# Hybrid decoder layer on eight cores: attention sums in four copies, foreign input in 28 pieces, convolutions one group later

**Profile.** The page is one execution under the profiler, slowest core; times in us unless marked ns, Lnnn a source line. Parts: engine busy times, 40 slices in busy tenths (PEclk is TensorE's granted clock), DMA queues, the critical chain, the costliest instruction groups (busy, mean ns, idle before and its releaser), DMA issues.

```text
span 1207.8 us, 21800 instructions; the slowest of 8 cores (1196.9 to 1207.8 us)
## 1 busy us (share of the span) xinstructions
PE 1100.8 (91%) x8030; PEld 674.5 (56%) x8042; DVE 580.2 (48%) x1377; ACT 298.8 (25%) x442; POOL 102.0 (8%) x196
## 2 busy tenths in 40 slices
PE   2697999999999997798777899999999999999995
PEld 1354556886666764466444556666666666654442
DVE  5572453426644267767777743333333333314433
ACT  3441133431111243344434321111111111102111
POOL 2010101110211100000000001011011010000000
PEclk9898999999999998899899989999999999999998
DMA  8937857643755532202232215063473482263442
GB/s 255 212 46 158 145 117 140 116 73 73 143 106 103 129 57 54 55 15 62 56 71 36 36 35 105 2 105 55 86 140 60 81 133 42 37 175 139 157 161 102
DMA packets 49359, 116.93 MB, mean 97 GB/s; under 512 B 5472, under 2 KB 11872, under 8 KB 45920
## 3 DMA queue, kind: packets, MB, share of 16 engines
q0 software_dynamic: 27648, 62.93, 32.2%
q1 hardware_dynamic: 21312, 52.35, 14.2%
q10 hardware_dynamic: 288, 0.18, 0.0%
HBM read 161.76 MB, written 16.58 MB: 148 GB/s over the span
## 4 chain that ended last, share of the span: by engine, by line
PE 78%; DVE 12%; issue 4%; ACT 3%; DMA 2%; DVEq 1%; SPq 0%; ACTq 0%
PE ps L1271 20%; PE ps L815 10%; PE ps L1323 10%; PE ps L769 9%; PE ps L648 9%; PE ps L1281 5%; PE ps L1275 5%; PE ps L692 3%; PE ps L921 2%; PE ps L1018 2%; DVE zoz L967 1%; DVE r L955 1%; PE ps L898 1%; DMA r<-usc 1%; DVE r L944 1%
## 5 line engine op out<-in xcount | busy, mean ns | idle before, releaser
L1271 PE MATMUL ps<-hTo,wring 128*128 128x384 bf16 x1536 | 258.2, 327 | 0.0
L1271 PEld LDWEIGHTS ps<-hTo,wring 128*128 128x128 bf16 x1536 | 150.6, 98 | 99.9 <-issue 1.0
L164 POOL DMA_DIRECT2D wring<-wp x176 | 93.4, 547 | 862.5 <-PE ps L1271 243.9
L648 PE MATMUL ps<-hTo,wring 128*128 128x384 bf16 x768 | 131.9, 334 | 9.9 <-ACT hTo L544 4.2
L769 PE MATMUL ps<-wring,hTo 128*128 128x256 bf16 x1152 | 137.1, 274 | 1.2 <-PE ps L898 1.2
L1288 ACT ACTIVATE zoz<-zoz 128x384 f32<-128x384 f32 x96 | 50.0, 522 | 317.3 <-DVE zoz L1286 317.3
L815 PE MATMUL ps<-hTo,wring 128*128 128x384 bf16 x768 | 125.0, 326 | 0.0
L769 PEld LDWEIGHTS ps<-wring,hTo 128*128 128x128 bf16 x1152 | 109.4, 98 | 21.8 <-issue 8.1
L904 ACT ACTIVATE r<-ps 128x1024 bf16<-128x1024 f32 (+2 forms) x104 | 93.2, 905 | 94.1 <-PE ps L898 72.4
L1286 DVE TENSOR_TENSOR zoz<-ps,R 128x384 f32<-128x384 f32 x96 | 53.5, 558 | 129.7 <-PE ps L1271 129.7
L648 PEld LDWEIGHTS ps<-hTo,wring 128*128 128x128 bf16 x768 | 75.9, 100 | 64.0 <-issue 17.9
(11 more groups left out here) (115 smaller groups left out, 1044.1 us busy)
## 6 DMA issues: line engine op xcount, KB each, us to landing
wring<-wp POOLq DMA_DIRECT2D x176, 256.0 KB, 7.2
r<-usc SPq DMA_DIRECT2D x32, 295.2 KB, 5.9
hTo<-xr SPq DMA_DIRECT2D x9, 1024.0 KB, 6.4
out<-hTo SPq DMA_DIRECT2D x18, 512.0 KB, 3.3
r<-xf SPq DMA_DIRECT2D x11, 768.0 KB, 9.0
r<-wop POOLq DMA_DIRECT2D x4, 1024.0 KB, 13.8
zoz<-wop POOLq DMA_DIRECT2D x4, 1024.0 KB, 15.0
r<-wout POOLq DMA_DIRECT2D x4, 1024.0 KB, 20.7
```

Of the source, the lines that this page charges most:

```text
L164: eng.dma_start(out=it[1][0], in_=it[1][1]).then_inc(self.dsem[it[2]], 16)
L648: t.op('pe', lambda e, dc=dc, x=x: e.matmul(bank(2 * par + x, n), lhsT=w[:, dc, 128 * x:128 * x + 128], rhs=hTo[:, dc, c:c + n], start=(dc ...
L1271: t.op('pe', lambda e, dc=dc, k=k, w=w, o=o, cs=cs, c0=c0, n=n: e.matmul(o[k], lhsT=w[:, dc, cs], rhs=hTo[:, dc, HALO + c0:HALO + c0 + n], ...
```

**Starting point.**

- time, median of 3 runs: 1209.65 us (1208.23 to 1210.04)
- profiled execution, its own time: 1209.35 us
- its span, slowest core (core 4, first half): 1207.8 us
- spans of cores 0, 2, 4, 6 (first half): 1207.8, 1205.1, 1207.8, 1205.3 us
- spans of cores 1, 3, 5, 7 (second half): 1200.4, 1202.4, 1196.9, 1198.6 us
- PE busy, core 4: 1100.8 us, 91%
- DVE busy, core 4: 580.2 us, 48%
- ACT busy, core 4: 298.8 us, 25%
- PE's wait for the first convolution's input, core 4 and core 3: 6.8 us on each
- GLU products of one unit, core 4 and core 3: 5.2 us, 4.4 us
- granted TensorE clock, cores: 0.966 to 0.976

**Task.**

```python
h = rms_norm(x, norm_pre_w)                       # x: (4, 2048, 2048)
proj = h @ w_in                                   # 2048 x 11264
q, k, v, z_a, u_glu, z_c, ga, gc = jnp.split(proj, split_points, axis=-1)
# branch A: 8 heads, two softmax maps per head, value width 128
q, k = partial_rotary(q), partial_rotary(k)
o = diff_attention(q, k, v, lam)                  # (softmax1 - lam * softmax2) @ v, causal
o = rms_norm(o, subln_w) * (1.0 - lam_init)
y_attn = (o * silu(z_a)) @ w_o_attn
# branch B: GLU, causal depthwise convolution of width 31, LayerNorm, swish
u = u_glu[..., :D_CONV] * sigmoid(u_glu[..., D_CONV:])   # with b_glu
u = layer_norm(causal_depthwise_conv(u, w_dw, b_dw), ln_g, ln_b)
y_conv = (silu(u) * silu(z_c)) @ w_pw2 + b_pw2
out = (sigmoid(ga) * y_attn + sigmoid(gc) * y_conv) @ w_out
x = x + rms_norm(out, norm_post_w)
```

**Change tried.** Sums of attention: four buffers `accs` in place of two, so that late arithmetic is forced out only when it is four slots old; in the first half ScalarE makes the copy out of PSUM, and ScalarE also makes all evictions of V (half of them before); one product `t0s` for both tiles of a slot in place of two. Foreign input of the second half: 28 pieces of 160 columns in four buffers of their own in place of 16 of 280 in three, one to a unit through the GLU and the za units; the norm factors of the foreign rows are made after the za units, in one go. The convolutions among the GLU units come after the third unit of each group of three in place of the second.

```diff
-            self.xtg = ((0, 280), (280, 280), (560, 280), (840, 280))
+            self.xtg = tuple((160 * k, 160) for k in range(7))
...
+    So_end = m.at
     u4 = m.bf(4 * NU).rearrange("p (j n) -> p j n", j=4)
-    xq_at = m.at
     wdg = [m.bf(1024).rearrange("p (k n) -> p k n", k=32) for k in range(2)]
-    dgx = [m.f32(128) for k in range(9)]
     ysq = m.f32(FM)
-    mq = Bump(r1, xq_at)
+    md = Bump(r1)
+    dgx = [md.f32(128) for k in range(9)] if NX else []
+    mq = Bump(r1, So_end)
...
-    Rx = m.f32(NX) if NX else None
+    rx_at = m.at
+    xso = [m.f32(4 * 160).rearrange("p (a n) -> p a n", a=4) for k in range(4)] if NX else []
+    Rx = Bump(r1, rx_at).f32(NX) if NX else None
...
-    accs = [m.f32(520)[:, 0:516].rearrange("p (b c n) -> p b c n", b=2, c=2) for k in range(2)]
-    t0s = [m.f32(128) for k in range(2)]
+    accs = [m.f32(520)[:, 0:516].rearrange("p (b c n) -> p b c n", b=2, c=2) for k in range(4)]
+    t0s = m.f32(256).rearrange("p (b n) -> p b n", b=2)
...
-                if vcnt[0] % 2:
+                if half == 0 or vcnt[0] % 2:
                     t.op('act', lambda e, sv=sv, dv=dv, rc=rc: e.activation(out=dv, in_=sv, func=AF.Copy, scale=rc),
...
-        while late and late[0][0] <= fk - 2:
+        while late and late[0][0] <= fk - 4:
             run_late(1)
-        ac, an = accs[fk % 2][:, 0:nq], ('accs', fk % 2)
+        ac, an = accs[fk % 4][:, 0:nq], ('accs', fk % 4)
...
-        t.op('dve', lambda e: e.tensor_copy(out=ac, in_=src), reads=[('ps', 4 + b) for b in range(nq)], writes=[an])
+        if half == 0:
+            t.op('act', lambda e: e.activation(out=ac, in_=src, func=AF.Copy), reads=[('ps', 4 + b) for b in range(nq)], writes=[an])
+        else:
+            t.op('dve', lambda e: e.tensor_copy(out=ac, in_=src), reads=[('ps', 4 + b) for b in range(nq)], writes=[an])
...
+             lambda: t.op('dve', lambda e: e.tensor_tensor(out=t0s[:, 0:nq, :], in0=ac[:, :, 0, 0:128], in1=rs[:, :, 0:1].to_broadcast([128, nq, 128]), op=ALU.mult),
+                          reads=[an, ('rs', fk)], writes=['t0s'])]
         for sub in range(nq):
...
-            f += [lambda sub=sub: t.op('dve', lambda e: e.tensor_scalar(out=t0s[sub], in0=ac[:, sub, 0, 0:128], scalar1=rs[:, sub, 0:1],
-                                                                        scalar2=None, op0=ALU.mult),
-                                       reads=[an, ('rs', fk)], writes=[('t0s', sub)]),
...
     if NX:
-        t.handover([('xs', 7)], [('xso', k) for k in range(3)])
         wait_for('sp', [('xs', 2)])
-        for i in range(3):
+        for i in range(4):
             xt_load(i)
...
     for n, (cc, g) in enumerate((cc, g) for cc in range(3, 8) for g in range(3)):
         glu_mm(cc, g)
-        if n % 3 == 1:
+        if n % 3 == 2:
             next_conv()
         glu_ev(cc, g)
-        for _ in range(2 if n in (2, 5, 8) else 1):
-            if NX and nx[0] <= NP:
-                oth_run()
+        if NX:
+            oth_run()
...
-    if NX:
-        oth_sums()
...
         if n in (3, 8, 13):
             next_conv()
-        if NX and n == 14:
-            oth_factors()
-        if NX and n == 15:
-            oth_spread()
         za_unit(g, u, zb)
+        if NX and nx[0] <= NP:
+            oth_run()
+            if n == 3:
+                oth_run()
...
+    if NX:
+        oth_sums()
+        t.handover([('So', k) for k in range(3)] + [('Sx', k) for k in range(8)], [('dgx', k) for k in range(9)])
+        t.handover([('xso', k) for k in range(4)], [('Rx', k) for k in range(3)])
+        oth_factors()
+        oth_spread()
     t.handover(phase1, kqbuf)
     cs_load(0)
     stats()
```

More of the change, by code:

```diff
@@ L450, in program @@
     xsq = [v.rearrange("p (a n) -> p a n", a=4) for v in xsq]
-    mi = Bump(zoz_a)
-    xso = [mi.f32(4 * 280).rearrange("p (a n) -> p a n", a=4) for k in range(3)] if NX else []
     me = Bump(hTo_a)
@@ L535, in xt_load @@
         c, n = H.xtg[g]
-        t.dma('sp', xso[idx % 3], piece(NH, c, n, q, idx), writes=[('xso', idx % 3)], key=('xso', idx % 3))
+        t.dma('sp', xso[idx % 4], piece(NH, c, n, q, idx), writes=[('xso', idx % 4)], key=('xso', idx % 4))
     def x_half(xv, nm, q, n, dst, hn):
@@ L572, in oth_half @@
         c, n = H.xtg[k]
-        xv, nm = xso[idx % 3], ('xso', idx % 3)
+        xv, nm = xso[idx % 4], ('xso', idx % 4)
         x_half(xv, nm, q, n, hTx[:, 4 * q:4 * q + 4, c:c + n], ('hTx', k, q))
@@ L579, in oth_sum @@
         c, n = H.xtg[k]
-        x_sum(xso[idx % 3], ('xso', idx % 3), q, Sx[:, c:c + n], ('Sx', k))
+        x_sum(xso[idx % 4], ('xso', idx % 4), q, Sx[:, c:c + n], ('Sx', k))
     def halo_copy():
         t.op('dve', lambda e: e.tensor_copy(out=hTx[:, :, NX - 32:NX], in_=hTo[:, :, 0:32]), reads=[('hTo', 0, q) for q in range(4)],
-             writes=[('hTx', 4, q) for q in range(4)])
-        t.op('dve', lambda e: e.tensor_copy(out=Sx[:, NX - 32:NX], in_=So[:, 0:32]), reads=[('So', 0)], writes=[('Sx', 4)])
+             writes=[('hTx', 7, q) for q in range(4)])
+        t.op('dve', lambda e: e.tensor_copy(out=Sx[:, NX - 32:NX], in_=So[:, 0:32]), reads=[('So', 0)], writes=[('Sx', 7)])
     own_res = [('hTo', g, q) for g in range(3) for q in range(4)]
-    oth_res = [('hTx', k, q) for k in range(5) for q in range(4)] if NX else []
+    oth_res = [('hTx', k, q) for k in range(8) for q in range(4)] if NX else []
     own_r = [('R1', g) for g in range(3)]
@@ L620, in oth_sums @@
     def oth_sums():
-        sum_cols([Sx[:, 128 * i:128 * i + 128] for i in range(9)], [('Sx', k) for k in range(5)])
+        sum_cols([Sx[:, 128 * i:128 * i + 128] for i in range(9)], [('Sx', k) for k in range(8)])
         rsqrt(rcol[:, 0:9], bank(6, 9), 9, 1024.0 / D, 1e-6, [('ps', 6)], ['rcolx'])
@@ L943, in finalize @@
         src = ps[:, 2048:2048 + 512 * nq].rearrange("p (b c n) -> p b c n", b=nq, c=2)[:, :, :, 0:129]
-        t.op('dve', lambda e: e.tensor_copy(out=ac, in_=src), reads=[('ps', 4 + b) for b in range(nq)], writes=[an])
+        if half == 0:
+            t.op('act', lambda e: e.activation(out=ac, in_=src, func=AF.Copy), reads=[('ps', 4 + b) for b in range(nq)], writes=[an])
+        else:
+            t.op('dve', lambda e: e.tensor_copy(out=ac, in_=src), reads=[('ps', 4 + b) for b in range(nq)], writes=[an])
         f = [lambda: t.op('dve', lambda e: e.reciprocal(out=rs, in_=ac[:, :, :, 128]), reads=[an, 'small'], writes=[('rs', fk)]),
              lambda: t.op('dve', lambda e: e.tensor_scalar(out=rs[:, :, 1], in0=rs[:, :, 1], scalar1=neglam, scalar2=None, op0=ALU.mult),
-                          reads=[('rs', fk), 'neglam'], writes=[('rs', fk)])]
+                          reads=[('rs', fk), 'neglam'], writes=[('rs', fk)]),
+             lambda: t.op('dve', lambda e: e.tensor_tensor(out=t0s[:, 0:nq, :], in0=ac[:, :, 0, 0:128], in1=rs[:, :, 0:1].to_broadcast([128, nq, 128]), op=ALU.mult),
+                          reads=[an, ('rs', fk)], writes=['t0s'])]
         for sub in range(nq):
@@ L951, in finalize @@
             on = ('osb', h % 2, i)
-            f += [lambda sub=sub: t.op('dve', lambda e: e.tensor_scalar(out=t0s[sub], in0=ac[:, sub, 0, 0:128], scalar1=rs[:, sub, 0:1],
-                                                                        scalar2=None, op0=ALU.mult),
-                                       reads=[an, ('rs', fk)], writes=[('t0s', sub)]),
-                  lambda sub=sub, oi=oi, on=on: t.op('dve', lambda e: e.scalar_tensor_tensor(
-                      out=oi, in0=ac[:, sub, 1, 0:128], scalar=rs[:, sub, 1:2], in1=t0s[sub], op0=ALU.mult, op1=ALU.add),
-                      reads=[an, ('rs', fk), ('t0s', sub)], writes=[on]),
+            f += [lambda sub=sub, oi=oi, on=on: t.op('dve', lambda e: e.scalar_tensor_tensor(
+                      out=oi, in0=ac[:, sub, 1, 0:128], scalar=rs[:, sub, 1:2], in1=t0s[:, sub, :], op0=ALU.mult, op1=ALU.add),
+                      reads=[an, ('rs', fk), 't0s'], writes=[on]),
                   lambda sub=sub, oi=oi, on=on, i=i: t.op('dve', lambda e: e.scalar_tensor_tensor(
-                      out=t0s[sub], in0=oi, scalar=1.0, in1=oi, op0=ALU.mult, op1=ALU.mult, accum_out=ssqh[:, h, i:i + 1]),
-                      reads=[on, 'small'], writes=[('t0s', sub), ('ssqh', h, i)])]
+                      out=t0s[:, sub, :], in0=oi, scalar=1.0, in1=oi, op0=ALU.mult, op1=ALU.mult, accum_out=ssqh[:, h, i:i + 1]),
+                      reads=[on, 'small'], writes=['t0s', ('ssqh', h, i)])]
         late.extend((fk, x) for x in f)
@@ L1091, in program @@
     t.handover([('xs', k) for k in range(7)], all_s1 + all_s2 + [('yT', cc, g) for cc in range(8) for g in range(NG)])
-    t.handover([('xsq', k) for k in range(2)], [('wdg', 0), ('wdg', 1), 'ysq'] + [('dgx', k) for k in range(9)])
+    t.handover([('xsq', k) for k in range(2)], [('wdg', 0), ('wdg', 1), 'ysq'] + [('u4', i) for i in range(4)])
     glu_mm(0, 2)
@@ L1111, in oth_run @@
             oth_sum(nx[0] - 1)
```

(31 more changed lines are left out.)

**Predicted.** TensorE bounds both programs and only its waits can shrink: first half 1208 - 22 - 5 - 5 = 1176 us, second half 1202 - 13 - 4 - 5 + 6 = 1186 us. The slower sets 1187 us with launch, range 1176 to 1200.

**After the run.** The edit saved 1.7% of the run time.

The changed kernel takes 1188.11 us (median of 3 runs, 1188.02 to 1191.4) against 1209.65 us: a ratio of 0.983, 95% interval 0.9815 to 0.9846.

| | before | after |
|---|---|---|
| spans of the first half's cores 0, 2, 4, 6 | 1207.8, 1205.1, 1207.8, 1205.3 us | 1186.5, 1177.6, 1179.4, 1177.8 us |
| spans of the second half's cores 1, 3, 5, 7 | 1200.4, 1202.4, 1196.9, 1198.6 us | 1179.0, 1177.3, 1178.7, 1178.4 us |
| first half, first GLU product to the statistics (median of 4 cores) | 251.1 us | 245.5 us |
| first half, attention stage up to the gates (median) | 267.2 us | 246.8 us |
| second half, first GLU product to the statistics (median) | 244.1 us | 229.6 us |

A forecast was written before the change was run, and what follows sets the result against it.

The forecast's parts named there:

- The copy, 22 us of waits: First half, attention: copying the sums on ScalarE, with four buffers, takes 22 of 26 us of waits off TensorE.
- The z units, 5 us: First half, z units of the convolution branch: a lighter VectorE queue gives back some 5 us of TensorE's waits.
- The first half's convolutions, 5 us: First half, first convolution: one more GLU unit (5.2 us) ahead hides about 5 of its 6.8 us wait for shifted input.
- The second half, 16 us: Second half's cores: 1202 - 13 - 4 - 5 + 6 = 1186 us, so this half would set the end.
- the gain of the pieces: Second half, GLU units: smaller foreign pieces, one to a unit, take 13 of 17.7 us of eviction waits off.
- that of the later convolutions: Second half, first convolution: its 6.8 us wait shrinks by a unit of 4.4 us, counted as 4 us.
- the sums' copy: Second half, attention: about 5 of TensorE's 7.2 us wait for the copy of the sums go.
- The chain for the foreign rows' factors: Second half, between z and K units: with nothing for TensorE beside it, the chain costs about 6.5 us.
- The strongest other side: Second half: 17.7 us stay, foreign pieces among z units add some 10 us, bubble 6.5 us; about 1213 us; slower: 0.05.

**Why the prediction was right, and where its sum was not.**

The forecast of 1187 us met 1188.11 us, a gain of 1.7% (ratio 0.983); that is clear of noise but under 2%, as the forecast itself was (1.9%), so the chance of 0.92 for "faster" went further than its own number if that means 2% or more. The main cause of the measured gain: in the first half, whose cores set the time, the copy of the attention sums out of PSUM left VectorE's queue for ScalarE's. TensorE's waits for it fell by 22.5 us, and with the copy alone put back on VectorE in the first half the kernel took 1205.32 and 1206.81 us. That the time could follow to 1188 us took the second half as well, whose cores ended at 1197 to 1202 us: it got 21 us shorter (medians of the profiled executions), 14.5 of them ahead of the LayerNorm statistics, where the later convolutions or the smaller foreign pieces bring nearly all of it, either of them alone.

**The copy, 22 us of waits: right in its wait and its mechanism, by luck in the time.** The copy on ScalarE and four buffers in place of two were to take 22 of 26 us off TensorE. Its waits for the copy fell from 26.2 to 3.7 us on core 4, and the attention stage from 267.2 to 246.8 us (medians of the first half's four cores). But the waits for the exponentials grew, so TensorE's time without work in the stage fell by 14.6 us only (49.6 to 35.0, medians); the other 5.4 us are busy time, 217.5 to 212.1 us for the same products, on core 4 at a granted clock of 0.97 for 0.94. The forecast had held that the gain can only come from waits. With four buffers but the copy back on VectorE, the stage took 263.5 to 266.6 us and the waits came back at 24.3 us; with ScalarE's copy and two buffers it took 248.5 to 250.4 us. So the engine is worth some 18 us and the buffers some 2 us at most, within the spread of the cores. I had put the gain down to both. It is mainly the place in the queue, not the copy's own speed: one full copy takes 689 ns on VectorE and 600 ns on ScalarE (medians), at most 3.6 us for all 40. The Trainium skill's page "VectorE: DVE Perf Modes" (section "The TRN2 errata") gives fixed terms and clocks by which it would be some 660 and 570 ns, an estimate; the difference of 90 ns agrees.

**The z units, 5 us: wrong.** A lighter VectorE queue was to shorten TensorE's waits in the convolution branch's z units, which stand in the attention stage. They are 12.8 us before and 12.3 us after on core 4, though VectorE's work in the stage fell from 192.6 to 163.2 us. Instead TensorE now waits 12.5 us for the exponentials on ScalarE (3.4 us before). V's evictions are not the reason: shared between the engines again, they leave 10.5 us. With the copy on VectorE, or with two buffers, that wait is 4.3 and 3.9 us, so it comes with the two together: with two buffers TensorE waits 12.4 us ahead of the product with V instead, and the sum stays (16.3 against 16.2 us). The second pair of buffers thus moved a wait and did not take it away; what in the queues makes it was not tried.

**The first half's convolutions, 5 us: right.** One more GLU unit ahead of the first convolution was to hide 5 of its 6.8 us wait for input. The stretch from the first GLU product to the statistics is 245.5 us, and 246.1 to 248.6 us in the four other kernels that keep the later convolutions; with the convolutions early again it is 252.2 us; before, 251.1 us.

**The second half, 16 us: the size was wrong, and so was the half that ends last.** I forecast 1176 us for the first half and 1186 for the second. The second half's cores end at 1177.3 to 1179.0 us, the first half's at 1177.6 to 1186.5, and in each of the three runs a first-half core was the slowest. The errors, the first half too low and the second too high, cancelled, and that is luck: in the profiled execution the median first-half core ended at 1178.6 us, and one core, 7 us and more behind its fellows, set the time.

Two steps of that sum failed. I added the gain of the pieces (13 us off the GLU units' waits for evictions) and that of the later convolutions (4 us off the first one's wait) as if they were independent, and I priced waits at their length alone.

- They overlap. The stretch from the first GLU product to the statistics is 244.1 us before, 230.3 us with the later convolutions alone, 231.8 us with the small pieces alone and 229.6 us with both. With the later convolutions in place, the pieces take 22 us out of the GLU stage (some 2 us of it are the foreign rows' sums, which moved) and the za stage returns it: with the old pieces the two parts take 90.7 and 60.7 us (medians), with the new ones 68.8 and 82.4 us. The eviction waits themselves fell by 14.7 us (17.7 to 3.0 on core 3), but with this order of convolutions the pieces brought the stretch about nothing. With the old pieces, the attention part and the second half's later convolutions the kernel took 1188.6 us.
- The slower products count. On core 3 the stretch has 209.5 us of TensorE's busy time before and 202.3 us after, for the same products. After a wait of 4.8 us the granted clock was 0.50 and then 0.54 over the next 4.9 us. Later, from the first product of queries with keys to the output product, busy time fell from 607.4 to 601.3 us while waits stayed at 21.5 and 21.3 us. With the attention part undone busy time is 601.5 us too, so that is not the attention part's doing. Before the change one of the four second-half cores has 603.2 us and the others 607 us, so cores of one kernel differ by nearly as much; what raised the clock there stays open.

The rest of the second half's terms: of the sums' copy, which stays on VectorE there, 5 of 7.2 us were to go, and 6.1 us are left. The chain for the foreign rows' factors, now with nothing for TensorE beside it, was to cost 6.5 us: 6.3 us of wait, and 4.18 us for the products behind it where the same ones took 2.2 us before. Making it earlier, among the last za units, did not help (second half 1182.5 to 1183.5 us): the foreign sums themselves are not done before 243.5 us in the changed kernel and 244.35 us there.

**The strongest other side: half came true.** Foreign pieces among the za units were to bring some 10 us of new waits while the GLU units' 17.7 us stayed. On core 3 two convolutions among the za units wait 2.5 us each, one for ScalarE and one for its input, the chain's 6.3 us and 2.25 us for the foreign rows' sums come on top, and the za stage is 19 us longer; but the GLU units' waits went, and their stage had gained more.

**What to carry to other kernels.**

A copy that frees PSUM for the next products belongs on the engine whose queue is short at that moment; here that gave back some 18 of 20 us, and more buffers 2 us at most. When two edits aim at the same stretch, forecast them together and test each alone: here the smaller pieces or the later convolutions alone took 12 to 14 us off it, and both 14.5. Follow moved work to where it goes: the stage that receives it gave back here the 22 us that the pieces had gained. Look for the wait that comes next: 22.5 us less at the copy were 14.6 us less idle time.

**What the runs showed of the hardware.**

Short waits can have a price too. In the changed kernel convolutions that began after waits of 2.07 and 2.5 us ran at a mean granted clock of 0.63 and took 4.90 us, against 3.22 us without a wait (windows of core 3: stretch, length, PE busy, PEclk, DMA share, GB/s; the first and the third row are GLU products, at full clock):

```profile
99.90:103.20 3.30, 3.30 (x25) 1.00 0.99 217
105.40:110.00 4.60, 4.60 (x64) 0.63 1.00 178
110.30:122.70 12.40, 12.40 (x96) 1.00 0.75 169
187.40:192.00 4.60, 4.60 (x64) 0.63 0.28 75
```

Not every such wait has it: in the kernel that had idle VectorE work put among the GLU units, a convolution among the za units that waited 2.65 us took 3.22 us (core 3). What makes the difference is not shown.

```profile
211.52 3.22 PE L693 MATMUL ps<-r 128*32 128x448 bf16 x64 [2.65 <-ACT r L576]
```

Cores with the same instructions differ by the clock. In the attention stage after the change, core 4 has 208.7 us of TensorE's busy time at a granted clock of 0.97 and core 0 has 215.1 us at 0.94, with 36.6 and 35.2 us not busy. Core 0 is the one that ends at 1186.5 us and sets the time, while the other three first-half cores end at 1177.6 to 1179.4 us; it lost 3.6 us of that in the attention stage (250.4 us for the median of 246.8) and 3.6 us ahead of the statistics (249.1 for 245.5).
